# Experts: the half-and-half down chunk loaded by one transfer to 128 partitions

### What is the reference?

```python
D_FF_EXPERT = 1408

def moe_ffn(h, router, w_gu, w_down):
    logits = (h @ router).astype(jnp.float32)
    top_v, top_i = lax.top_k(logits, TOP_K)
    w = jax.nn.softmax(top_v, axis=-1)
    combine = jnp.sum(jax.nn.one_hot(top_i, N_EXPERTS, dtype=jnp.float32) * w[..., None], axis=-2)
    gu = jnp.einsum('btd,edf->btef', h, w_gu)
    g, u = jnp.split(gu, 2, axis=-1)
    act = jax.nn.silu(g) * u * combine[..., None].astype(h.dtype)
    return jnp.einsum('btef,efd->btd', act, w_down)
```

### What was edited?

The two transfers of the half chunks, 64 rows of 4 KB each to 64 partitions each, become one. Its source is a view of the expert's down rows as two halves of 704 rows, cut to the last 64 rows of each: two blocks of 64 consecutive rows. Its destination is the same place in slot 10, on all 128 partitions. The count that TensorE waits for goes from 64 to 48, since three transfers fill the slot.

```diff
-        LANDED = {j: 16 for j in GATE + UP} | {8: 32, 9: 32, 10: 64, SPARES: 48}
+        LANDED = {j: 16 for j in GATE + UP} | {8: 32, 9: 32, 10: 48, SPARES: 48}
         HALF = 2 * PW
@@
                     elif j == 10:
                         down(4 * P, 1, 0)
-                        down(5 * P, 1, 1, 0, HB)
-                        down(HALF + 5 * P, 1, 1, HB, HB)
+                        src = dn[e].rearrange("e (h r) n -> (e h) r n", h=2)[:, 5 * P:HALF]
+                        sp.dma_start(ring[:, at[j], DM:2 * DM], src).then_inc(moe_in[j], 16)
                         down(HALF + 2 * P, 1, 2)
```

### Where does the old version spend its time?

How to read it: one execution, slowest core, us unless ns; L and a number is a source line. 1 busy time by engine, 2 the same in 40 slices (tenths; PEclk the granted TensorE clock), 3 DMA queues, 4 the chain that set the end, 5 groups by cost and what they waited for, 6 DMA issues and landing times.

```text
span 2231.1 us, 44218 instructions
## 1 busy us (share of the span) xinstructions
PE 2119.8 (95%) x19301; PEld 1539.4 (69%) x19301; DVE 770.3 (35%) x1716; ACT 381.7 (17%) x800; POOL 127.0 (6%) x221
## 2 busy tenths in 40 slices
PE   6998999999999999979999999999998899999798
PEld 4776878888888544435687788888877775444355
DVE  2235735777323300000312355562337533000002
ACT  1124431000101100000232210002143421000000
POOL 3100011111000000000000011110000000000000
PEclk8999999999999999999999999999999999999999
DMA  9964049987455799999585799653440078999993
GB/s 337 274 239 128 13 155 346 326 294 252 133 186 182 280 369 380 373 374 376 169 256 188 245 342 290 234 179 114 132 141 13 17 256 294 371 375 370 376 373 126
DMA packets 377800, 550.92 MB, mean 247 GB/s; under 512 B 13712, under 2 KB 330000, under 8 KB 372288
## 3 DMA queue, kind: packets, MB, share of 16 engines
q1 hardware_dynamic: 350112, 466.59, 61.9%
q0 software_dynamic: 21968, 76.84, 10.3%
q10 hardware_dynamic: 5536, 4.73, 0.6%
HBM read 537.64 MB, written 14.93 MB: 248 GB/s over the span
## 4 chain that ended last, share of the span: by engine, by line
PE 72%; SPq 12%; DVE 7%; DMA 5%; issue 2%; ACT 2%; ACTq 0%; DVEq 0%
PE ps L686 69%; SPq L502 8%; DMA work<-in_ada_w 3%; SPq L506 2%; SPq L528 1%; DMA ring<-in_moe_w_gu 1%; DVE ring L2136 1%; DVE ring L2130 1%; ACT ring L1568 1%; DVE work L2556 1%; DVE ring L2111 1%; DVE work L1969 1%; ACT work L1568 1%; DVE ring L2155 1%; PE ps L872 0%
## 5 line engine op out<-in xcount | busy, mean ns | idle before, releaser
L686 PE MATMUL ps<-hT,ring 128*128 128x256 f32 x3200 | 715.7, 383 | 2.9 <-DVE hT L1979 2.5
L686 PE MATMUL ps<-ring,work 128*32 128x352 f32 (+5 forms) x7864 | 673.7, 446 | 46.9 <-DMA ring<-in_moe_w_gu 30.8
L686 PEld LDWEIGHTS ps<-hT,ring 128*128 128x128 f32 x3200 | 609.8, 192 | 115.7 <-issue 21.5
L686 PEld LDWEIGHTS ps<-ring,work 128*32 128x32 f32 (+2 forms) x7864 | 325.2, 116 | 365.8 <-issue 258.1
L1568 ACT ACTIVATE work<-ps 128x256 f32<-128x256 f32 (+9 forms) x226 | 102.1, 454 | 1328.2 <-PE ps L686 1085.7
L686 PE MATMUL ps<-work,ring 128*128 128x256 f32 (+1 forms) x1344 | 283.5, 369 | 0.2
L686 PEld LDWEIGHTS ps<-work,ring 128*128 128x128 f32 (+1 forms) x1344 | 238.0, 185 | 33.6 <-issue 1.1
L2556 DVE SCALAR_TENSOR_TENSOR work<-work,csil 128x1024 f32<-128x1024 f32 x196 | 239.2, 1279 | 43.0 <-DMA work<-in_ada_w 42.7
L2452 DVE TENSOR_TENSOR work<-work,ps 96x352 f32<-96x352 f32 (+1 forms) x68 | 35.4, 521 | 399.5 <-PE ps L686 399.2
L686 PE MATMUL ps<-ring 64*64 64x64 f32 (+1 forms) x4192 | 150.7, 232 | 17.6 <-DVE ring L2155 9.4
L686 PEld LDWEIGHTS ps<-ring 64*64 64x64 f32 x4192 | 127.9, 136 | 32.3 <-DVE ring L2155 13.8
(11 more groups left out here) (268 smaller groups left out, 1064.0 us busy)
## 6 DMA issues: line engine op xcount, KB each, us to landing
ring<-in_moe_w_gu SPq DMA_DIRECT2D x128, 1408.0 KB, 14.2
work<-in_ada_w POOLq DMA_DIRECT2D x112, 512.0 KB, 6.3
ring<-in_ff_w_gu SPq DMA_DIRECT2D x88, 512.0 KB, 7.6
ring<-in_ada_w SPq DMA_DIRECT2D x40, 1024.0 KB, 8.5
ring<-in_moe_w_down SPq DMA_DIRECT2D x80, 512.0 KB, 11.5
ring<-in_dn_w_in SPq DMA_DIRECT2D x32, 1024.0 KB, 5.5
ring<-in_moe_w_down SPq DMA_DIRECT2D x32, 1024.0 KB, 13.1
ring<-in_ff_w_down SPq DMA_DIRECT2D x44, 512.0 KB, 9.0
```

What stands on the lines that cost most here:

```text
L686: return pe.matmul(out, lhsT, rhs, start=start, stop=stop, **kw)
```

### What were the times without the change?

| | |
|---|---|
| time, median of 3 runs | 2240.56 us (2228.16 to 2241.64) |
| profiled execution, its own time | 2232.89 us |
| its span | 2231.1 us |
| TensorE busy (PE) | 2119.8 us, 95% of the span |
| mean granted TensorE clock | 0.979 |
| bytes read from HBM | 537.64 MB |
| bytes by DMA over the span | 550.92 MB, mean 247 GB/s |

### Faster or slower?

Run time went up by 2.9%.

The change makes the kernel slower: 2301.72 us (median of 4 runs, 2298.65 to 2303.0) against 2236.03 us for the kernel before in the same comparison. The ratio is 1.0294, 95% interval 1.0255 to 1.0333. The profiled execution has a span of 2299.4 us, 68.3 us more than before.

What follows compares the result with a forecast made beforehand. The prediction took the load of the experts' weights as the limit, with TensorE close behind. Six loads times 9.3 us in each of two layers, 112 us, adjusted for slack and a new wait, gave 2240 + 110 = 2350 us, range 2285 to 2405 us.

Steps and rivals of the forecast that it cites:

- The load of the weights bounds the narrow rounds: Between 800 and 1010 us DMA engines are busy in every slice at about 395 GB/s; TensorE is close behind.
- The transfer runs on two engines: The new transfer, outermost dimension 2, gives two DMA engines 256 KB each where each of 16 had 32 KB.
- Nothing hides the 224 KB more on these two engines: At 24.7 GB/s per engine the extra 224 KB take 9.3 us; each expert load goes from 46.2 to about 55.5 us.
- Six loads at full price in each layer: Of eight expert loads per layer, six pay 9.3 us each: 56 us per layer, 112 us for both.
- The slack of a few microseconds: The little slack that TensorE had takes a few us off the 112 us.
- A new wait for the late down chunk: TensorE waits anew for the late down chunk, which puts back some of the time that slack takes off.
- The chance of no change: Transfer still dealt over all 16 engines, 32 KB each; time stays near 2240 us; chance of within 1%: 0.18.

### Why was the prediction right, and where its sum was too high?

**The main cause.** The new transfer reads its source as 2 blocks of 64 rows, and the chip deals it out over two DMA engines instead of 16. These two get 256 KB each instead of 32 KB, in a stretch in which all engines were already busy nearly all the time (DMA share 1.06). One expert load took 54.2 us instead of 46.2 us. What shows it is the number of blocks: one transfer to 128 partitions from 16 blocks of 8 rows took 2232.55 us (the kernel before, beside it: 2233.76 us) with 46.1 us per load, and from 4 blocks of 32 rows 2262.49 us with 49.5 us per load; from 2 blocks, the change itself, it was 2301.72 us (the kernel before, beside it: 2236.03 us) with 54.2 us. Two transfers to 64 partitions each, as before the change, but each from 2 blocks of 32 rows, took 2304.02 us. So the merging, the 128 partitions and a source in pieces cost nothing that can be measured; the outermost dimension of 2 costs it all. The number of engines can be seen too: behind transfers from 4 blocks the DMA share fell to 0.26, and behind two transfers from 2 blocks each it stood at 0.12 to 0.13, against 4/16 = 0.25 and 2/16 = 0.125.

The Trainium skill, "DMA: Bandwidth & Descriptors", section "Why a DMA increments its semaphore by 16 and not by 1", says that the engines used are the largest number up to 16 that divides the slowest dimension of both sides. The runs agree for 16, 4 and 2: 46.1, 49.5 and 54.2 us per load. The same section of the Trainium skill says that such a transfer issued from SyncE takes the lowest-numbered engines. The run with two transfers to 64 partitions, each from 2 blocks, agrees that they use the same ones: it took 54.4 us per load, not 49.5 us. Which of the 16 they are, no run here shows.

**Point by point.** An expert layer works seven narrow rounds and then a wide one, each with its own expert load.

- The load of the weights bounds the narrow rounds, and TensorE is close behind: right. The DMA share was 1.06 over five loads before. As soon as the two engines took longer, TensorE's waits for weights rose from 33.8 to 81.6 us.
- The transfer runs on two engines: right. Behind it the DMA share falls to 0.16 and the rate to 60 GB/s.
- Nothing hides the 224 KB more on these two engines, so each load takes 9.3 us more: too high, 8.0 us was measured in layer 1. With a second such transfer in each load, each load took 9.4 us more, so the price holds once nothing else is in the way. An estimate from these runs: of a load of 16896 KB (eight gate and up pieces of 1408 KB, and 1408 down rows of 4 KB) each of 16 engines carried 1056 KB before, and the two engines 1280 KB after and 1504 KB with two such transfers. In 46.2, 54.2 and 63.6 us this is 23.4, 24.2 and 24.2 GB/s. That one and two such transfers give the same rate says that the two engines were the limit in both. At 24.2 GB/s the load before would have taken 44.7 us, so it had 1.5 us in which the engines were not the limit, and the first transfer used them up. With 4 blocks the same estimate gives 48.7 us where 49.5 us was measured, so it is rough, and what the 1.5 us were was not isolated.
- Six loads at full price in each layer, 112 us for both layers less "a few" of slack, 110 us in all: this is the term that was mis-sized. What reached the end of the layer was only the delay of the load that feeds the last narrow round. In layer 1 that load starts 33.3 us later (1001.71 against 968.39 us): 1.3 us from the first of the bound loads and 4 x 8.0 us. The last narrow round starts 31.4 us later (1023.18 against 991.77 us), and the wide round 33.0 us later (1076.80 against 1043.76 us). Layer 3 loses the other 35 us. So it was 33 and 35 us per layer, not 56 us.
- The slack of a few microseconds: too small. The load for the wide round starts 41.0 us later (1055.96 against 1014.99 us), but before the change it started 28.8 us ahead of the wide round, and after it still 20.8 us, and the wide round waited for no weights in either kernel. That took 8 us back. The new transfer of that last load is hidden too, behind the wide round.
- A new wait for the late down chunk puts some back: it came, but small. The waits for down rows rose from 3.0 to 33.2 us over the kernel, yet most of that is how the later loads show themselves; in the last narrow round of layer 1 it was 1.97 us.
- The chance of no change, with the transfer dealt out over its 64 inner rows or the 128 partitions: this did not happen. The time that it gives is what the source of 16 blocks gave.

The timeline of TensorE, from the start of the last narrow round of layer 1 to the start of the wide one, first in the kernel before and then in the kernel after: start us, us, engine, line, operation, and in brackets the idle time before it and what ended it.

```profile
991.77 26.60 PE L686 MATMUL ps<-ring,work 128*32 128x352 f32 x320 [9.22 <-DMA ring<-in_moe_w_gu]
...
1043.76 28.67 PE L686 MATMUL ps<-ring,work 128*128 128x352 f32 x96 [0.27 <-ACT work L1568]
```

```profile
1023.18 26.03 PE L686 MATMUL ps<-ring,work 128*32 128x352 f32 x320 [6.97 <-DMA ring<-in_moe_w_gu]
...
1066.04 6.68 PE L686 MATMUL ps<-ring,work 128*32 128x256 f32 x120 [1.97 <-DMA ring<-in_moe_w_down]
...
1076.80 28.67 PE L686 MATMUL ps<-ring,work 128*128 128x352 f32 x96 [0.31 <-ACT work L1568]
```

Before, the last wait for weights ended at 991.77 us, a whole round ahead of the wide one; after, at 1066.04 us, inside the last narrow round. And the windows of 60.6 us that follow, the wide round, in which TensorE never waits, before and after (us from the start, busy time of PE, PEld, DVE, ACT and POOL with their instructions, granted TensorE clock, DMA share, GB/s):

```profile
1043.76:1104.32 60.56, 60.56 (x211) 37.38 (x212) 9.26 (x26) 7.90 (x14) 4.04 (x5) 1.00 0.58 206
```

```profile
1076.80:1137.37 60.57, 60.57 (x212) 37.44 (x213) 9.23 (x26) 7.90 (x14) 4.03 (x5) 1.00 0.66 248
```

The wide round takes the same time, with a mean DMA share of 0.66: here the overloaded engines cost nothing. The time, 2301.72 us, was inside the range (2285 to 2405 us) with the mechanism that was forecast, but the sum for the extra time, 110 us, was well above the 66 us measured.

### What carries over to other kernels?

Before merging transfers, write down the outermost dimension of both sides as the instruction will carry it: a source of 2 blocks put 512 KB on 2 of 16 DMA engines and cost 66 us over 16 loads, while one transfer of the same size from 16 blocks cost and gained nothing. Judge the price by the busiest engine, not by the bytes, where the load is the limit; then count only the loads whose delay the consumer feels, since the first such transfer per load went partly into slack (66 us) and a second one cost twice as much (132 us).

### What did the runs show of the hardware that was not expected?

The longer of the new waits show up twice, since the granted clock of TensorE is low after them. The same 56 matmuls of a narrow round in the timeline of TensorE, before behind a wait of 0.69 us, and after behind one of 7.79 us:

```profile
977.85 4.70 PE L686 MATMUL ps<-ring,work 128*32 128x512 f32 x56 [0.69 <-DMA ring<-in_moe_w_down]
```

```profile
902.19 7.42 PE L686 MATMUL ps<-ring,work 128*32 128x512 f32 x56 [7.79 <-DMA ring<-in_moe_w_down]
```

The windows view of the kernel after, around that wait; the columns are as above, with the granted clock as the third number from the end:

```profile
896.00:898.00 2.00, 0.00 (x0) 0.00 (x0) 0.00 (x0) 0.00 (x0) 0.00 (x0) 0.97 0.45 136
898.00:900.00 2.00, 0.00 (x0) 0.00 (x0) 0.00 (x0) 0.00 (x0) 0.00 (x0) 0.50 0.30 70
...
904.00:906.00 2.00, 2.00 (x16) 0.49 (x12) 0.00 (x0) 0.00 (x0) 0.00 (x0) 0.50 1.05 379
...
908.00:910.00 2.00, 1.61 (x28) 0.60 (x20) 0.21 (x1) 0.23 (x1) 0.00 (x0) 0.97 1.07 399
```

The clock falls to its lower level (0.50, 1.2 GHz) during the wait and is back only at about 908 us, while the matmuls at work since 902.19 us take 7.42 us, where they took 4.70 us at a granted clock of 1.00. Over the whole kernel the same 19301 matmuls are busy for 2119.8 us before, 2140.0 us after and 2156.9 us with two such transfers per load, as the waits for weights grow from 33.8 to 81.6 and 194.4 us. The mean granted clock goes from 0.979 to 0.968 with the change. Some 20 of its 68 us are booked in this way, as busy time and not as waits. They are no addition to the 8.0 us per load, since the loads were the limit; but a reader of the waits alone finds 48 us and misses the rest.

The other surprise is how a transfer on two engines holds up the queue. Its own issue takes 0.63 us, but the issue behind it took 8 to 9 us in five of the seven bound loads of layer 1 (8.94 us in the one that starts at 1001.71 us, where all eight issues of this place took 8.83 us together before), and the other 14 engines went almost idle (DMA share 0.12 to 0.19) instead of running ahead into the next transfers. Why they could not run ahead was not tested.
